# Expert up rows of the prompt tiles: one dense product over the streamed up table in place of gathers per token

### What is the reference?

```python
def _peer_ffn(h, w_query, sub_keys, expert_down, expert_up):      # xb: tokens x 1024
    q = (xb @ w_query).reshape(PEER_BLOCK, 8, 2, 128)
    s = jnp.einsum('nhpd,pkd->nhpk', q, sub_keys)                  # 2 x 128 key scores per head
    top_s, top_i = lax.top_k(s, 16)
    cand_s = top_s[:, :, 0, :, None] + top_s[:, :, 1, None, :]     # 16 x 16 pairs
    cand_e = top_i[:, :, 0, :, None] * 128 + top_i[:, :, 1, None, :]
    best_s, best_j = lax.top_k(cand_s, 16)
    experts = take_along_axis(cand_e, best_j)                      # high key * 128 + low key
    gates = jax.nn.softmax(best_s, axis=-1)
    act = gelu(jnp.einsum('nd,nhkd->nhk', xb, expert_down[experts]))
    coef = gates * act
    return jnp.einsum('nhk,nhkd->nd', coef, expert_up[experts])

x = x + gate1 * mix                      # mix: attention and spatial gate, from w_in, w_branch_a/b, w_out
h = _rmsnorm(x, g2) * (1.0 + scale2) + shift2
x = x + gate2 * _peer_ffn(h, w_query, sub_keys, e_down, e_up)
y = _rmsnorm(x, g_final)
```

### What does the change do?

For the prompt tiles no up row is gathered. When a tile's coefficients are complete they stay in `gates`, and its high and low keys in `keys`. TensorE transposes all three. For each token two one-hot matrices are formed from the column of its 128 experts: low key, weighted by the coefficient, and high key. Their product, 128 x 128, is the token's coefficient for every one of the 16,384 experts. ScalarE copies it out and stores it in DRAM (`coef_dram`, 8 blocks per tile). Then the up table is streamed row block by row block (128 experts x 4 KB each), and each is multiplied by the four tiles' coefficients into all eight banks. The first block is taken by tiles 0 to 2 alone, in eight steps of the row loop beside the last tile's one-hots, and again by tile 3 at the end. The sample tile keeps gathers, all summed by VectorE; the norms and stores of all tiles come at the end. The ring of down rows grows from 5 (later 8) to 9 places.

```diff
+DENSE = [0, 1, 2, 3]
+S_FIRST = FIRST[SAMPLE] * TOPK
+S_ROWS = EVENTS - S_FIRST
+
+
+D_SLOTS, U_SLOTS = 9, 5
...
+def built_from(t):
+
+    return TOPK * (FIRST[t] + STEPS[t] - 1) + 1
+
+
+BUILD = {}
+for _t in DENSE:
+    for _q in range(QUADS):
+        if _t == DENSE[-1]:
+            _at = built_from(_t) + 2 + _q // 4
+        else:
+            _at = built_from(_t) + 3 + 7 * (_q // 4) + _q % 4
+        BUILD.setdefault(_at, []).append((_t, _q))
+TURN_AT = {built_from(_t) + 1: _t for _t in DENSE}
+BEHIND = {_t: 0 if _t == DENSE[-1] else 2 for _t in DENSE}
...
+def stage_of(t, part):
+
+    return 1 + part % 2 if t == DENSE[-1] else 0
...
+PASSES = [(0, DENSE[:-1])] + [(_b, DENSE) for _b in range(1, BLOCKS)] + [(0, DENSE[-1:])]
+DENSE_ROWS = [(_p, _b, _k, _ts) for _p, (_b, _ts) in enumerate(PASSES) for _k in range(BLOCK)]
+X_SLOTS = 6
+X_AT = places(lambda n: n % 4 if n < BLOCK else (n - BLOCK) % X_SLOTS, range(len(DENSE_ROWS)))
...
+ROWS_PER_EVENT = 2
...
+    coef_dram = nc.dram_tensor("dense_coefs", (len(DENSE), BLOCKS, P, P * BLOCK), F32, kind="Internal").ap()
...
+        def piece(p, t):
+
+            places = (kT_flat[:, 0:2048], kT_flat[:, 2048:4096], wrows[:, 2048:4096], wrows[:, 4096:6144],
+                      vv[:, 0:2, :].rearrange("p t d -> p (t d)"), vv[:, 2:4, :].rearrange("p t d -> p (t d)"),
+                      U[:, 0:2048], U[:, 2048:4096])
+            return places[4 * (p % 2) + t]
...
+            def load_pieces(p, ts):
+
+                b = PASSES[p][0]
+                if p >= 2:
+                    sp.wait_ge(s_dense, BLOCK * (p - 1))
+                for t in ts:
+                    if t not in stored:
+                        coefs_stored(sp, t)
+                        stored.append(t)
+                    sp.dma_start(piece(p, t), coef_dram[t, b]).then_inc(s_piece[p % 2], 16)
+
+            def load_row(n):
+
+                _, b, k, _ = DENSE_ROWS[n]
+                s, _, before = X_AT[n]
+                if before is not None:
+                    sp.wait_ge(s_dense, before + 1)
+                elif s == 2:
+                    sp.wait_ge(s_cst[0], 16 * STAGE_TOTAL[0])
+                elif s == 4:
+                    sp.wait_ge(s_cfull, QUADS * len(DENSE))
+                e = BLOCK * b + k
+                sp.dma_start(x_row(s), up[e * P:(e + 1) * P, :]).then_inc(s_xrow[s], 16)
+
+            load_pieces(0, DENSE[:-1])
+            for n in range(2):
+                load_row(n)
...
-                up_row(u)
+                if u >= S_FIRST:
+                    up_row(u)
...
-            def sum_row(u):
-
-                m, k = divmod(u, TOPK)
-                t, h = STEP[m]
-                slot, use, _ = U_AT[u]
-                n = PE_BEFORE[u]
-                if u == PE_TILE[t][0] and ORDER.index(t):
-                    pe.wait_ge(s_comb, ORDER.index(t))
-                pe.wait_ge(s_diag, n + 1)
-                pe.wait_ge(s_up[slot], 16 * use)
-                rows = NS if t == SAMPLE else P
-                for half in range(2):
-                    mm = nc.tensor.matmul(bank[6 + half][0:rows, :], diag[:, n % 8, 0:rows],
-                                          u_row(slot)[:, half * 512:(half + 1) * 512], start=(u == PE_TILE[t][0]),
-                                          stop=(u == PE_TILE[t][-1] and t != SAMPLE))
-                mm.then_inc(s_psum, 1)
...
+            def turn_choice(t):
+
+                pe.wait_ge(s_coef, FIRST[t] + STEPS[t])
+                pe.wait_ge(s_cev, QUADS * t)
+                for j, src in enumerate((keys[:, 0, t % 2], keys[:, 1, t % 2], gates[:, t])):
+                    mm = nc.tensor.transpose(bank[6][:, j * P:(j + 1) * P], src, ident[:])
+                mm.then_inc(s_ct, 1)
+
+            def spread(t, q):
+
+                n = QUADS * t + q
+                pe.wait_ge(s_hot, n + 1)
+                if n >= 2:
+                    pe.wait_ge(s_cev, n - 1)
+                for k in range(4):
+                    mm = nc.tensor.matmul(bank[6 + n % 2][:, k * P:(k + 1) * P], hots[:, n % 2, 0, k, :],
+                                          hots[:, n % 2, 1, k, :], start=True, stop=True)
+                mm.then_inc(s_cfull, 1)
+
+            def dense():
+
+                evacuated(pe, fill_base(LASTG, "query") + 2 * NH)
+                for n, (p, b, k, ts) in enumerate(DENSE_ROWS):
+                    if k == 0:
+                        pe.wait_ge(s_piece[p % 2], 16 * PIECES_BEFORE[p])
+                    if ts[-1] == DENSE[-1] and p == 1 and k == 0:
+                        pe.wait_ge(s_cev, QUADS * len(DENSE))
+                    slot, use, _ = X_AT[n]
+                    pe.wait_ge(s_xrow[slot], 16 * use)
+                    for t in ts:
+                        coefs = piece(p, t).rearrange("p (n i) -> p i n", i=BLOCK)[:, k, :]
+                        rows_before = [r for r in DENSE_ROWS[:n] if t in r[3]]
+                        rows_after = [r for r in DENSE_ROWS[n + 1:] if t in r[3]]
+                        for half in range(2):
+                            mm = nc.tensor.matmul(bank[2 * t + half][:, :], coefs, x_row(slot)[:, half * 512:(half + 1) * 512],
+                                                  start=not rows_before, stop=not rows_after)
+                    mm.then_inc(s_dense, 1)
+                    yield
...
+            product = dense()
...
-                if e >= 1 and by_pe(e - 1):
-                    sum_row(e - 1)
+                if e in TURN_AT:
+                    turn_choice(TURN_AT[e])
+                for t, q in BUILD.get(e, []):
+                    spread(t, q)
+                if DENSE[-1] in [t for t, _ in BUILD.get(e, [])]:
+                    for _ in range(ROWS_PER_EVENT):
+                        next(product)
                 while done < len(DUE) and DUE[done] <= e:
                     next(other)
                     done += 1
-            fold_sums()
+            for _ in product:
...
-            def diagonal(u):
-
-                m, k = divmod(u, TOPK)
-                n = PE_BEFORE[u]
-                act.wait_ge(s_coef, m + 1)
-                if n >= 8:
-                    act.wait_ge(s_psum, n - 7)
-                one = fold if STEP[m][0] == SAMPLE else ident
-                nc.scalar.activation(diag[:, n % 8, 0:one.shape[1]], one[:], ACT.Copy,
-                                     scale=coef[:, m % 2, k:k + 1]).then_inc(s_diag, 1)
...
+            def choice_turned(t):
+
+                act.wait_ge(s_ct, t + 1)
+                nc.scalar.copy(turned_keys[:].rearrange("p a n -> p (a n)"), bank[6][:, 0:3 * P]).then_inc(s_ctv, 1)
+
+            def set_down(t, q):
+
+                n, part = QUADS * t + q, q // 4
+                s = stage_of(t, part)
+                if n == 0:
+                    places_consumed(act, 1, 1)
+                if q % 4 == 0:
+                    if STAGE_USES[t, part]:
+                        act.wait_ge(s_cst[s], 16 * STAGE_USES[t, part])
+                    elif s:
+                        stored_scores(act, LASTG, NH - 1)
+                act.wait_ge(s_cfull, n + 1)
+                dst = stage(s).rearrange("p (b n i) -> p n b i", b=BLOCKS, n=16)[:, 4 * (q % 4):4 * (q % 4) + 4]
+                nc.scalar.copy(dst, bank[6 + n % 2][:, :].rearrange("p (n b i) -> p n b i", n=4, b=BLOCKS)).then_inc(s_cev, 1)
+                if q % 4 == 3:
+                    act.wait_ge(s_cev, n + 1)
+                    act.dma_start(coef_dram[t].rearrange("b p c -> p b c")[:, :, 256 * part:256 * (part + 1)],
+                                  stage(s).rearrange("p (b c) -> p b c", b=BLOCKS)).then_inc(s_cst[s], 16)
...
+                out = coef[:, m % 2, :] if t == SAMPLE else gates[:, t, h * TOPK:(h + 1) * TOPK]
...
+            def one_hots(t, q):
+
+                n = QUADS * t + q
+                dve.wait_ge(s_ctv, t + 1)
+                if n < 2:
+                    places_consumed(dve, 2, 1)
+                else:
+                    dve.wait_ge(s_cfull, n - 1)
+                for k in range(4):
+                    high, low, weight = (turned_keys[:, a, 4 * q + k:4 * q + k + 1] for a in range(3))
+                    nc.vector.tensor_scalar(hots[:, n % 2, 0, k, :], iota_f[:], low, weight, ALU.is_equal, ALU.mult)
+                    ins = nc.vector.tensor_scalar(hots[:, n % 2, 1, k, :], iota_f[:], high, None, ALU.is_equal)
+                ins.then_inc(s_hot, 1)
...
+                    dve.wait_ge(s_dense, len(DENSE_ROWS) - (BLOCK if t != DENSE[-1] else 0))
+                    source = banks[:, D * t:D * (t + 1)]
...
+                for t, q in BUILD.get(e, []):
+                    one_hots(t, q)
+                if e > S_FIRST:
...
+            nc.vector.drain().then_inc(s_fold, 1)
+            dve.wait_ge(s_fin, 16 * len(FINAL_LOADS))
+            for order, t in enumerate([SAMPLE] + DENSE):
+                finish(order, t)
```

(171 more changed lines are left out.)

181 lines of the change are left out of this document (49 added, 132 removed).

### What does the profiler show before the change?

The page is one execution under the profiler, slowest core; times in us unless marked ns, Lnnn a source line. Parts: engine busy times, 40 slices in busy tenths (PEclk is TensorE's granted clock), DMA queues, the critical chain, the costliest instruction groups (busy, mean ns, idle before and its releaser), DMA issues.

```text
span 2259.2 us, 24518 instructions
## 1 busy us (share of the span) xinstructions
PE 1781.4 (79%) x7694; PEld 1199.5 (53%) x7694; DVE 1544.0 (68%) x3454; ACT 548.8 (24%) x1192; POOL 1294.4 (57%) x1196
## 2 busy tenths in 40 slices
PE   4989779899995958977889768875787777776675
PEld 2779768777874636744677237653553222322121
DVE  1221486897878677789786567778667766778874
ACT  1240113873111211254210312111222212211210
POOL 0020175755556646678754646666667777766674
PEclk9999989999998979978975769997899999999898
DMA  9998799989999989999999799999999999999997
GB/s 344 418 323 329 268 340 415 412 334 329 397 390 358 392 340 398 412 398 328 400 400 339 297 391 399 412 401 346 413 408 372 402 408 409 408 401 369 359 389 290
DMA packets 216481, 843.69 MB, mean 373 GB/s; under 512 B 26527, under 2 KB 32855, under 8 KB 194848
## 3 DMA queue, kind: packets, MB, share of 16 engines
q0 software_dynamic: 167168, 605.66, 69.4%
q1 hardware_dynamic: 35044, 215.27, 24.3%
q10 hardware_dynamic: 14140, 21.19, 2.7%
HBM read 825.22 MB, written 16.80 MB: 373 GB/s over the span
## 4 chain that ended last, share of the span: by engine, by line
PE 29%; DMA 25%; DVE 16%; POOL 13%; issue 8%; DVEq 5%; ACT 2%; ACTq 1%; POOLq 0%
DMA gather_ring<-in_expert_down,expert_numbers 16%; PE bank L932 10%; PE bank L923 8%; DMA gather_ring<-in_expert_up,expert_numbers 7%; PE bank L1278 6%; POOL gather_ring L887 6%; POOL gather_ring L868 6%; DVE gather_ring L2041 4%; DVE expert_sums L2072 3%; PE bank L1144 2%; POOL weight_chunks L868 1%; POOL v_tokens L887 1%; ACTq L1341 1%; DVE score_scratch L1945 1%; PE bank L965 1%
## 5 line engine op out<-in xcount | busy, mean ns | idle before, releaser
L868 POOL DMA_INDIRECT gather_ring<-in_expert_down,expert_numbers x510 | 598.2, 1173 | 527.7 <-DVE expert_dots L2041 274.2
L1278 PE MATMUL bank<-gather_ring,coef_diagonals 128*128 128x512 f32 (+1 forms) x1128 | 621.2, 691 | 326.8 <-DMA gather_ring<-in_expert_up,expert_numbers 210.4
L887 POOL DMA_INDIRECT gather_ring<-in_expert_up,expert_numbers x531 | 567.8, 1069 | 238.3 <-issue 143.2
L2041 DVE CUSTOM_DVE_ANT_0 gather_ring<-gather_ring,h_tiles 128x1024 f32<-128x1024 f32 x410 | 500.1, 1225 | 240.5 <-DMA gather_ring<-in_expert_down,expert_numbers 224.5
L1278 PEld LDWEIGHTS bank<-gather_ring,coef_diagonals 128*128 128x128 f32 (+1 forms) x1128 | 217.7, 208 | 646.2 <-issue 494.4
L932 PE MATMUL bank<-hT,weight_chunks 128*128 128x256 f32 (+2 forms) x1952 | 360.2, 344 | 25.9 <-ACT qT L1374 11.4
L932 PEld LDWEIGHTS bank<-hT,weight_chunks 128*128 128x128 f32 x1952 | 330.1, 197 | 69.0 <-issue 47.8
L2072 DVE SCALAR_TENSOR_TENSOR expert_sums<-gather_ring,expert_coefs,expert_sums 128x1024 f32<-128x1024 f32 x245 | 314.9, 1285 | 16.8 <-DMA gather_ring<-in_expert_up,expert_numbers 8.7
L923 PE MATMUL bank<-weight_chunks,hT 128*128 128x256 f32 x896 | 199.3, 380 | 0.0
L923 PEld LDWEIGHTS bank<-weight_chunks,hT 128*128 128x128 f32 x896 | 169.8, 191 | 31.4 <-issue 9.1
L2041 DVE CUSTOM_DVE_ANT_0 gather_ring<-gather_ring,bank 128x1024 f32<-128x1024 f32 x100 | 122.1, 1221 | 67.5 <-DMA gather_ring<-in_expert_down,expert_numbers 59.3
(11 more groups left out here) (272 smaller groups left out, 2073.2 us busy)
## 6 DMA issues: line engine op xcount, KB each, us to landing
weight_chunks<-in_w_in SPq DMA_DIRECT2D x74, 1024.0 KB
weight_chunks<-in_w_query SPq DMA_DIRECT2D x19, 1024.0 KB
gather_ring<-in_w_ada SPq DMA_DIRECT2D x14, 1024.0 KB
weight_chunks<-in_w_out SPq DMA_DIRECT2D x11, 1024.0 KB
weight_chunks<-in_w_ada SPq DMA_DIRECT2D x10, 1024.0 KB
gather_ring<-in_w_in SPq DMA_DIRECT2D x10, 1024.0 KB
weight_chunks<-in_w_branch_a SPq DMA_DIRECT2D x9, 1024.0 KB
weight_chunks<-in_w_branch_b SPq DMA_DIRECT2D x9, 1024.0 KB
```

The lines of the kernel that those rows point to most:

```text
L868: pool.indirect_dma_start(out=d_row(slot), out_offset=None, in_=down, in_offset=bass.IndirectOffsetOnAxis(ap=expert[:, t, h * TOPK + k:h * ...
L887: pool.indirect_dma_start(out=u_row(slot), out_offset=None, in_=up, in_offset=bass.IndirectOffsetOnAxis(ap=expert[:, t, h * TOPK + k:h * T ...
L1278: mm = nc.tensor.matmul(bank[6 + half][0:rows, :], diag[:, n % 8, 0:rows], u_row(slot)[:, half * 512:(half + 1) * 512], start=(u == PE_TIL ...
L2041: nc.vector.tensor_tensor_reduce(out=row, in0=row, in1=x, scale=1.0, scalar=0.0, op0=ALU.mult, op1=ALU.add, accum_out=dots[:, m % 2, k:k + ...
```

### How long did it take before?

| quantity | value |
|---|---|
| median of three runs | 2246.42 us |
| profiled execution: span | 2259.2 us |
| TensorE busy / VectorE busy | 1781.4 us (79%) / 1544.0 us (68%) |
| GpSimd busy / ScalarE busy | 1294.4 us (57%) / 548.8 us (24%) |
| moved by DMA | 843.69 MB, mean 373 GB/s |
| software queue (gathers) | 605.66 MB, 69.4% of 16 engines' span |
| mean granted TensorE clock | 0.891 |

### Faster or slower?

The kernel now needs 24.5% more time.

The changed kernel takes 2799.74 us (median of four runs, 2792.44 to 2809.41), the kernel before 2249.2 us (median of four). The ratio is 1.2446, with a 95% interval of 1.2405 to 1.2487: 550 us slower. The forecast was slower too, but at 2,580 us with a range up to 2,720.

A forecast was written before the change was run, and what follows sets the result against it. The prediction took VectorE to bound the kernel until row 506 and TensorE alone after it: 1,640 + 930 + 10 = 2,580 us, range 2,450 to 2,720.

The forecast's parts named there:

- transfers would stop being the limit: Whole kernel: 268 MB of up gathers go, about 143 MB are added; transfers fall about 15% and other engines take over.
- VectorE, 1,280 us of work until the product starts: Row loop: dots 640 us, choices, norms and gates about 400, one-hot operations about 240; about 1,280 us busy.
- The 240: Row loop: 1,024 one-hot operations on VectorE at 0.2 to 0.28 us each, about 240 us.
- At 90% busy: Row loop: VectorE's 1,280 us take 1,420 us at 90% busy, from a start near 250 us.
- row 506: The row VectorE must reach before the four-tile product starts; forecast near 1,640 to 1,670 us.
- the 96 products of the first block have cover: Row loop's end: of 1,024 us of added TensorE work, only 96 have cover.
- A tail of 928 products at 1.0 us: After row 506: 928 products of 128x512 at 1.0 us, TensorE alone setting the end, 930 us.
- The sum: Whole kernel: 1,640 until row 506, 930 of products, 10 for the last tile's finish, 2,580 us.
- The clock as a risk to the tail: Tail: a granted clock of 0.81 would lengthen it by about 100 us.
- The way to be not slower: Tail: at 0.5 us a product, tail 465 us, end 2,120 us; chances faster 0.04, same 0.01.

### Why the prediction had the direction right and the time wrong

The main cause of the slower kernel: the float32 product of the whole up table with four tiles is 1,024 TensorE products of 128x512, 0.859 us each, and 928 of them can only start when the last prompt tile's coefficients exist. They run alone for 797 us at the end, TensorE 100% busy, where the kernel before took its 648 products between gathers and front pieces. Halving the columns of each streamed product took 364 us away (2,436 us against 2,800). The main cause of the miss in time: the forecast let the loop ahead of that product run at VectorE's pace, 90% busy, and it ran with VectorE 74% busy, so the product began 350 us late.

The account by runs: taking the prompt tiles' up rows away alone gives 360 us (2,249 to 1,889). Against that kernel the change adds 911 us. Forming the one-hots and coefficients of tiles 0 to 2 adds 234 of them, by the run that left it out (2,566 us). The other 677 compare the ends of two runs. Without up rows the last dot product of a prompt tile came near 1,670 us, and 217 us followed, for the sample tile's rows and the finish. In the run without the one-hots of tiles 0 to 2 it came some 65 us earlier, and about 955 us followed: the last tile's one-hots with the first block, the 797 us product and the finish, with the sample tile's rows hidden under the product. Why that loop reaches this place 65 us sooner wasn't tested (the ring of down rows has nine places instead of five and later eight is one candidate).

Point by point:

- **That transfers would stop being the limit, at about 718 MB:** right. 714.91 MB were moved, and the share is 0.79 over the row loop, where it was 0.96 to 1.02. From 2,000 to 2,200 us they were full again, under a TensorE that was busy throughout.
- **VectorE, 1,280 us of work until the product starts:** right, in sum and in parts. It was busy 1196.88 + 82.86 = 1,280 us from 260 to 1,990 us; the 1,024 one-hot operations took 243 us of it (240 forecast), the dot products about 640, the rest about 400. The 240 was partly luck: it took 0.2 to 0.28 us an operation, with only one of 0.282 us on the same shape to go by, which would give 289.
- **At 90% busy, so the last tile's one-hots done (row 506) at 1,640 to 1,670 us: this step failed.** The streamed product of all tiles began at 1,990 us, and VectorE was 74% busy from 260 us on (1,280 of 1,730 us). Nothing read from the kernel before supported 90%: it had VectorE at 70 to 78% in these stages. Against 90%, the first 440 us lost 134 us, 700 to 1,600 us lost 131, 1,600 to 1,850 us nothing, and the stretch with the last tile's one-hots 43; the rest of the 350 is a start at 260 us in place of 250, and that 250 + 1,420 is 1,670, of which the sum took the lower end, 1,640. Until 700 us the loop went at the pace of TensorE's front pieces: 90% busy, 128 rows in 440 us, and still 128 rows with the one-hots of tiles 0 to 2 left out and 126 with no up rows and no one-hots at all. After that the one-hots, about 180 us of VectorE's time for tiles 0 to 2, delayed the product by 235 us though VectorE was idle for a quarter of the loop. The runs show that its idle time was no room for them; what held each wait was not separated.
- **That the 96 products of the first block have cover:** wrong. In the stretch of 135 us their 12 products a step (10.4 us) and the work on the last tile's one-hots (6 us) went one after the other, 16 to 17 us a step; with products half as wide a step took 11.4 us. VectorE waited there for the products of earlier one-hots, since the one-hots have only two buffers and TensorE takes the 12 products in between. The forecast put this term at nothing.
- **A tail of 928 products at 1.0 us, set by TensorE alone:** right in kind and count, too dear in size. 1.0 us was read from products that stood between waits at a granted clock of 0.92; back to back at a clock of 1.00 they took 0.859 us, so 797 us in place of 930. "TensorE: Matmul & The Clock Gate" in the Trainium skill, section "Wait — 56ns, not 53.3ns?", gives 215.7 ns from one back-to-back matmul of 512 columns to the next once the engine is warm. Four times that is 863 ns, as an estimate, and the trace has 859. That a float32 product is four such passes fits, but no run here shows it.
- **The sum:** 1,990 + 797 + 10 = 2,797 us against 1,640 + 930 + 10. The row loop was 350 us late, the tail 133 us short. The term that did the damage was the start; the error in the tail hid more than a third of it.
- **The clock as a risk to the tail (0.81 for about 100 us more):** did not come, the tail had 1.00. From 0.92 to 0.81 the forecast's own 930 us would grow by 126.
- **The way to be not slower (a product costs what one record shows, 0.5 us):** did not come; two records a product is what the tail shows, 1,856 for 928.

### What carries over to other kernels?

Before gathers are traded for a dense product, price the product at the engine's full rate and ask where it can stand: here it costs 1,024 x 0.859 = 880 us, and taking the gathers and sums away gave only 360. Work that must wait for the last tile's result has no cover but what comes after it; here that was 64 sample rows. And when an engine is neither idle nor full, its busy time alone is no forecast, and its idle time need not be room for new work: about 180 us of one-hot operations delayed the product by 235 us in a loop where VectorE was idle for a quarter of the time. In hindsight the busy share that the same loop had before (70 to 78%) was the better guess: 1,280 us at that share, from 260 us on, is 1,900 to 2,090 us, and 1,990 was measured. Last, the mean length of a record times the count can overstate an engine's time: 512 records of 364 ns and 512 of 283 ns make 331 us, where VectorE was busy with them for 243.

### What did the runs show of the hardware?

- With 512 columns a product the granted clock was 1.00 (the 2.4 GHz level) over the tail, with 256 columns 0.96, and with 8 columns 0.50 (the 1.2 GHz level) over all 419 us, though matmul records covered 92% of them. So an experiment that shrinks products to remove their cost can change the clock too: a product took 0.448 us with 256 columns at 0.96 and 0.434 with 8 columns at 0.50. "TensorE: Matmul & The Clock Gate" in the Trainium skill, section "What's actually happening", describes a clock gate with these two levels; the tails at 1.00 and 0.50 agree.
- In the changed kernel the clock was also 0.50 from 1,600 to 1,850 us, where TensorE had little but one-hot products. Their records had a mean of 339 ns from 700 to 1,200 us (clock 0.79) and 441 ns here. All engines in two parts of it, then the one-hot products alone in either stretch:

```profile
1600.00:1700.00 100.00, 37.86 (x147) 32.26 (x145) 91.31 (x295) 18.80 (x30) 37.28 (x33) 0.50 0.67 218
1700.00:1800.00 100.00, 0.00 (x0) 0.00 (x0) 88.23 (x235) 11.04 (x17) 62.96 (x50) 0.50 0.92 336
```

```profile
L1361 PE MATMUL bank<-gather_ring 128*128 128x128 f32 x368 | 65.2, 339 | 61.1 <-DVE gather_ring L2170 40.7 <-ACT gather_ring L1724 13.8 <-DVE hT L1911 6.5
...
L1361 PE MATMUL bank<-gather_ring 128*128 128x128 f32 x147 | 38.2, 441 | 57.8 <-DVE gather_ring L2170 57.8
```

- A weight load from the coefficient blocks, whose columns lie 16 numbers apart, took a mean of 295 ns in the tail at a clock of 1.00. In the kernel before, the loads of the same 128x128 size for 128x512 products, from packed diagonals, took means of 189 and 217 ns. That the spacing is the reason wasn't tested. In the tail the loads cost nothing, since TensorE's matmul was busy 796.68 of 797 us. With 256 columns they were busy 397.48 of 436 us, and a product took 0.448 us, a little more than half of 0.859.
